# Differential attention's P V as two pairs of 64-key matmuls, the second pair one step later

## The diff under test

Each differential P V, two matmuls over 128 keys, becomes four over 64 keys, in two pairs. A pair uses both halves of the array: one half for the first map's bank, the other half for the second map's bank. The first pair of step g runs in step g; the second pair, with the halves exchanged, runs in step g+1, behind that step's scores and ahead of its first pair. Which half goes first alternates with the step. A new semaphore (`half`) orders the second pair after the first, and `pv` is now raised by the second pair. In a chunk's last step the second pair follows the row sums at once.

```diff
+        def at_pe_half(pe, g, e, start, stop):
+            V3 = Vs[slot_of[g // 256]][:, 0:64 * 128].rearrange("p (t c) -> p t c", c=128)
+            for mp, r0 in ((0, 64 * e), (1, 64 - 64 * e)):
+                ins = pe.matmul(O_ap[:, 512 * mp:512 * mp + 512], lhsT=V3[r0:r0 + 64, g % 64, :], rhs=p_sb[g % NPB][r0:r0 + 64, 512 * mp:512 * mp + 512],
+                                start=start, stop=stop)
+            return ins
+
+        def at_pe_first(pe, g):
+            at_pe_half(pe, g, g % 2, g % 64 == 0, False).then_inc(a.half, 1)
+
+        def at_pe_second(pe, g):
+            pe.wait_ge(a.half, g - GB + 1)
+            at_pe_half(pe, g, 1 - g % 2, False, g % 64 == 63).then_inc(a.pv, 1)
+
...
                 else:
-                    V3 = Vs[sl][:, 0:64 * 128].rearrange("p (t c) -> p t c", c=128)
-                    pe.matmul(O_ap[:, 0:512], lhsT=V3[:, t, :], rhs=P[:, 0:512], start=st, stop=sp_)
-                    pe.matmul(O_ap[:, 512:1024], lhsT=V3[:, t, :], rhs=P[:, 512:1024], start=st, stop=sp_).then_inc(a.pv, 1)
+                    if not st:
+                        at_pe_second(pe, g - 1)
+                    at_pe_first(pe, g)
...
                     ins.then_inc(a.lb, 1)
+                    if sp_:
+                        at_pe_second(pe, g)
```

More of the change, by code:

```diff
@@ L788, in build_program @@
         akv = [es.enter_context(nc.semaphore(f"a_kv{i}")) for i in range(2)]
-        a = Sems(nc, es, "a_", "s p pv lb acc oc oev lev lout l8 sum8 l2 r8 rsc rb oaT L0 l0c ddx ddy dds dsq ss ssc sso c4 cln crs rso rsb obT")
+        a = Sems(nc, es, "a_", "s p half pv lb acc oc oev lev lout l8 sum8 l2 r8 rsc rb oaT L0 l0c ddx ddy dds dsq ss ssc sso c4 cln crs rso rsb obT")
         A_R8, A_OA = 14, 30
```

## The computation

```python
def diff_attention(q, k, v, lam):             # 4 heads, 2 maps each, s = 8192, d = 64, v has 128 columns
    ...
        sc = jnp.einsum('bhcqd,bhcsd->bhcqs', qi, k).astype(jnp.float32) * scale
        p = jax.nn.softmax(sc, axis=-1)
        diff = (p[:, :, 0] - lam * p[:, :, 1]).astype(v.dtype)
        return jnp.einsum('bhqs,bhse->bhqe', diff, v)
```

## The kernel as it stood

| | |
|---|---|
| median of the timed runs | 3260.34 us |
| profiled execution | 3253.68 us |
| its span on the slowest core (all cores: 3233.8 to 3252.6) | 3252.6 us |
| TensorE (PE) busy | 2878.2 us, 88% |
| ScalarE (ACT) busy | 2394.6 us, 74% |
| VectorE (DVE) busy | 1422.4 us, 44% |

### Its profile

How to read it: one execution, slowest core, us unless ns; L and a number is a source line. 1 busy time by engine, 2 the same in 40 slices (tenths; PEclk the granted TensorE clock), 3 DMA queues, 4 the chain that set the end, 5 groups by cost and what they waited for, 6 DMA issues and landing times.

```text
span 3252.6 us, 66298 instructions; the slowest of 8 cores (3233.8 to 3252.6 us)
## 1 busy us (share of the span) xinstructions
PE 2878.2 (88%) x21351; PEld 1103.1 (34%) x21568; DVE 1422.4 (44%) x2235; ACT 2394.6 (74%) x2832; POOL 228.4 (7%) x154
## 2 busy tenths in 40 slices
PE   6888999777777777777899999999999999999999
PEld 3455544322222222222222222222222234444444
DVE  3666666000000001000377777777777777312212
ACT  4556645799999999999999999999999953311111
POOL 4445400000000000000000000000000000000000
PEclk9999999999999999999999999999999999999999
DMA  7666422312211111111311200020020037413212
GB/s 173 172 185 194 156 84 105 91 22 41 44 25 34 35 21 23 27 33 22 79 28 21 63 18 11 15 63 18 11 66 12 18 115 236 147 58 127 78 39 91
DMA packets 149707, 227.73 MB, mean 70 GB/s; under 512 B 71008, under 2 KB 109024, under 8 KB 145408
## 3 DMA queue, kind: packets, MB, share of 16 engines
q1 hardware_dynamic: 122464, 160.03, 15.8%
q0 software_dynamic: 26912, 63.44, 8.8%
HBM read 207.19 MB, written 68.16 MB: 85 GB/s over the span
## 4 chain that ended last, share of the span: by engine, by line
PE 51%; ACT 30%; issue 10%; DMA 5%; DVE 3%; ACTq 1%; SPq 0%; DVEq 0%; POOL 0%; POOLq 0%
ACT p_sb L970 28%; PE ps L886 6%; PE ps L932 5%; PE ps L1429 5%; PE ps L1412 5%; PE ps L1414 5%; PE ps L933 4%; PE ps L590 3%; PE ps L882 3%; DMA xt<-x_all 3%; PE ps L927 2%; PE ps L366 2%; PE ps L365 2%; PE ps L944 1%; PE ps L1210 1%
## 5 line engine op out<-in xcount | busy, mean ns | idle before, releaser
L970 ACT ACTIVATE p_sb<-ps 128x1024 bf16<-128x1024 f32 x2048 | 1934.2, 1027 | 101.3 <-PE ps L887 29.3
L1068 DVE TENSOR_TENSOR accL<-accL,p_sb 128x512 f32<-128x512 f32 x1008 | 696.7, 691 | 239.2 <-ACT p_sb L970 213.9
L882 PE MATMUL ps<-U,kTs 64*64 64x512 bf16 x4096 | 422.5, 397 | 214.0 <-ACT p_sb L970 186.7
L927 PE MATMUL ps<-p_sb,Vs 64*64 64x512 bf16 x4096 | 415.7, 379 | 18.9 <-DVE o_f L1055 18.9
L886 PE MATMUL ps<-U,kTs 64*128 64x512 bf16 x1024 | 388.0, 379 | 21.4 <-ACT p_sb L970 14.0
L933 PE MATMUL ps<-p_sb,Vs 128*128 128x512 bf16 x1024 | 388.1, 379 | 16.8 <-issue 11.6
L887 PE MATMUL ps<-U,kTs 64*128 64x512 bf16 x1024 | 395.5, 386 | 0.0
L932 PE MATMUL ps<-p_sb,Vs 128*128 128x512 bf16 x925 | 360.3, 389 | 0.4 <-ACT p_sb L970 0.3
L882 PEld LDWEIGHTS ps<-U,kTs 64*64 64x64 bf16 x4096 | 138.8, 103 | 607.4 <-issue 606.2
L1053 DVE COPY o_f<-ps 64x1024 f32<-64x1024 f32 x16 | 19.6, 1226 | 559.3 <-PE ps L927 559.3
L886 PEld LDWEIGHTS ps<-U,kTs 64*128 64x128 bf16 x1024 | 94.6, 92 | 427.7 <-issue 427.7
(11 more groups left out here) (168 smaller groups left out, 2940.0 us busy)
## 6 DMA issues: line engine op xcount, KB each, us to landing
xt<-x_all SPq DMA_DIRECT2D x64, 512.0 KB, 6.9
r_f<-r_scr SPq DMA_DIRECT2D x32, 512.0 KB, 3.6
tab<-tab_all SPq DMA_DIRECT2D x20, 512.0 KB, 8.6
kT_scr<-U SPq DMA_DIRECT2D x16, 640.0 KB, 4.2
kTs<-kT_scr SPq DMA_DIRECT2D x5, 2048.0 KB, 7.9
Wgs<-wgate_scr POOLq DMA_DIRECT2D x10, 1024.0 KB, 6.1
Wus<-wup_scr POOLq DMA_DIRECT2D x10, 1024.0 KB, 8.3
vB_scr<-vstB SPq DMA_DIRECT2D x16, 512.0 KB, 9.1
```

Of the source, the lines that this page charges most:

```text
L882: ins = pe.matmul(Sg[k0:k0 + 64, 512 * mp:512 * mp + 512], lhsT=kTs[sl][r0:r0 + 64, t * 128 + k0:t * 128 + k0 + 64], rhs=qT_all[r0:r0 + 64 ...
L927: ins = pe.matmul(O_ap[o0:o0 + 64, 512 * mp:512 * mp + 512], lhsT=V3[r0:r0 + 64, t, 65 * mp:65 * mp + 64], rhs=P[r0:r0 + 64, 512 * mp:512 ...
L970: act.activation(out=p_sb[g % NPB][:], in_=Sb[g % 2][:], func=AF.Exp, scale=0.125).then_inc(a.p, 1)
L1068: dve.tensor_tensor(out=acc[:], in0=acc[:], in1=P[:, 0:512], op=ALU.add).then_inc(a.acc, 1)
```

## Measured

Faster: a run takes 0.51% less time than it did.

The kernel takes 3240.98 us (median of 5, 3238.73 to 3243.28) against 3260.34 us. The ratio to the kernel before is 0.9949, 95% interval [0.9934, 0.9963]: 17 us less, 12 to 22 us by the interval. The profiled execution's span is 3238.3 us (all cores: 3224.5 to 3238.3).

A forecast was written before the change was run, and what follows sets the result against it. The prediction took ScalarE to set the pace in the differential half, with TensorE just behind. From 3260 us it took 28 us for the row-sum gaps and added back 4 us for chunk ends: 3236 us, between 3208 and 3264 us.

The forecast's parts named there:

- ScalarE sets the pace, TensorE is late only at the row sums: Differential half of the attention: ScalarE busy 738.6 of 800 us, TensorE just behind; 0.16 us gap after every four exponentials.
- The cost is the change of tile shape: Differential half, scores to P V: changing between 64-row and 128-row tiles makes it 0.32 us, against 0.21 us without a change.
- Each pair takes one pass: New P V pairs run side by side on the array's halves: two passes per step as before, two shape changes fewer.
- the slower side: P V halves not side by side: four passes, a step 0.2 us longer, about 3465 us; slower by over 2%: chance 0.09.
- 0.11 us less at each of 256 row sums, 28 us: Every fourth differential step: scores behind the row sums come 0.11 us earlier, gap 0.16 to about 0.05 us, 28 us saved.
- The second pair behind the last row sums costs some 4 us: At 16 chunk ends: P V's second half follows the sums and delays the output copy, mostly hidden; some 4 us lost.
- At most 74 us to win, from ScalarE's idle time: Differential half: closing every ScalarE gap (56.4 us idle over 781 steps) would win about 74 us over 1,024 steps.

## Review

### Why the prediction was right, and one term too large

The prediction said 3236 us, 24 us less than before; measured are 3241 us, 17 us less by the ratio (12 to 22), and 14.4 us less in the traces, all of it in the differential half of the attention. The stated range, 3208 to 3264 us, would have held no change at all, so that the time fell inside it shows little; what bears the mechanism out are the distances between instructions. The main cause: P V in 64x128 tiles has the scores' shape, so the shape change between scores and P V is gone (0.32 us from start to start before, 0.23 us after), and in every fourth step, where TensorE also makes row sums and holds up ScalarE, the next scores come 0.09 us sooner (1.19 to 1.10 us from scores to scores).

- *ScalarE sets the pace, TensorE is late only at the row sums*: right. The median step of ScalarE stays 0.92 us in both kernels; nearly all of the gain is in the step that follows the sums, which goes from 1.19 to 1.10 us in the median. What TensorE saves in the other steps became idle time ahead of the scores (21.4 to 79.7 us).
- *The cost is the change of tile shape*: shown from both sides. With the second map's P V moved a step on but left in 128-row tiles, the row-sum step stayed at 1.19 us and the time at 0.9985 of before. With the last two shape changes of the row-sum step taken out as well (its row sum as one 64x128 matmul over fewer keys), the step fell to 0.92 us and the kernel to 3205 us, with the differential half 35 us below the changed kernel's. The Trainium skill, page "TensorEngine Tiling (Array Packing)", Key Properties, says that a change of tiling mode, not of the tile alone, drains TensorE. The runs agree so far as each change of shape measured here cost about 0.09 us, the one in columns alone too: with row sums in 64x32 tiles P V to sums and sums to scores took 0.54 and 0.32 us, against 0.45 and 0.24 us in 64x128. A drain as such is not seen in them.
- *Each pair takes one pass*: right. The four P V matmuls start as two pairs 0.22 us apart (0.61 us for all four, 0.38 us for one), so the slower side, where they run one by one at about 3465 us, did not come about. Its price, 0.2 us on each of 1,024 steps, was also too high, since it leaves out that a plain step had 0.06 us to spare (0.32 + 0.23 + 0.31 us of TensorE against 0.92 us of ScalarE).
- *0.11 us less at each of 256 row sums, 28 us*: this term was too large. TensorE saves 0.09 us rather than 0.11 us there, because 64x128 to 64x128 takes 0.23 us and not the 0.21 us read from the 64x64 tiles of the other half. In the median step ScalarE gets all of the 0.09 us (1.19 to 1.10), on average 0.07 us: after the change about one in seven of these steps takes 1.12 to 1.28 us, nearly always the same steps on all 8 cores, since P V there starts some 0.25 to 0.40 us behind the scores in place of 0.23; why it does, the traces do not tell. And 14 of the 16 row sums of a chunk gain, not all: behind one of them ScalarE is held up by other work of its own (its step is 1.60 us in both kernels), and the last belongs to the next point. 14 x 16 x 0.07 us are 16 us.
- *The second pair behind the last row sums costs some 4 us*: right that it costs, but smaller and by another path. The prediction saw the copy of the output delayed, most of it behind the full-precision sum; ScalarE's step that follows the copy and that sum did not grow (1.97 us before, 1.96 us after). Instead the pair now stands between those sums and the scores that ScalarE needs; that step is 0.13 us longer (1.19 to 1.31 us), 2 us over the chunks. The timeline after the change at a chunk's end, TensorE only, with the sums at 1979.15, the extra pair at 1979.48 and the scores behind it:

```profile
1979.15 0.40 PE L961 MATMUL ps<-p_sb,ones_b 128*32 128x512 bf16 x4
1979.48 0.39 PE L907 MATMUL ps<-p_sb,Vs 64*128 64x512 bf16 x2
1979.71 0.38 PE L886 MATMUL ps<-U,kTs 64*128 64x512 bf16 x1
...
1981.60 0.39 PE L907 MATMUL ps<-p_sb,Vs 64*128 64x512 bf16 x2
1982.14 0.61 PE L907 MATMUL ps<-p_sb,Vs 64*128 64x512 bf16 x4 [0.15 <-PE ps L907]
```

- *At most 74 us to win, from ScalarE's idle time*: this ceiling was read too low. An exponential lasts 1.025 us in the records but the next starts 0.92 us after it, so a gap of 0.16 us in the idle column stands for 0.25 us: four exponentials with a row-sum step take 3.93 us, four at 0.92 us 3.68 us. By starts, 1,024 steps of 0.92 us would be 942 us, 106 us under the 1048 us of before.

What the prediction did not say is what the delay is for. With both pairs in one step the second waits for the end of the first (0.54 us from start to start against 0.22 us), plain steps take 0.97 us, row-sum steps 1.41 us, and the kernel took 3363 to 3368 us. The Trainium skill, page "TensorEngine Tiling (Array Packing)", Gotcha 1: PSUM Pressure, says that tiles in different rows must not access one PSUM bank at the same time and that software has to see to it; no run here tried it without the wait. Because the halves alternate with the step, the second pair of one step and the first pair of the next put the same half on the same bank; the program has no wait between these two, and they start 0.22 us apart.

### What to carry to other kernels

Where TensorE alternates between short matmuls, read the distance from start to start wherever the tile column changes (here 64\*128, 128\*128, 128\*32) and compare it with one where it doesn't; bring neighbours to one shape first where the extra time ends in the wait of the engine that sets the pace. Splitting a contraction over the array's halves cost no pass here, but the second half waited for the end of the first in the same bank (0.54 us): put other matmuls between them. And count an engine's lost time by the starts of its instructions, not by its idle column, where records overlap.

### What the runs showed of the hardware

- A change of tile shape cost TensorE about 0.09 us between 512-column matmuls at a granted clock of 0.99 to 1.00, the 2.4 GHz level. A change of columns alone (from two 64x128 passes to 64x32 and back: 0.54 and 0.32 us) cost as much as one of rows and columns (to 128x32 and back: 0.54 and 0.33 us); without a change it was 0.45 and 0.24 us.
- A pair that waits for the end of the pair before it starts 0.53 to 0.55 us after it, instead of 0.22 us.
- Exponentials of 128x1024 that last 1.025 us each start every 0.92 us.
